# The first expert's tokens picked and the last expert's rows summed by slot matrices on TensorE, in a two-layer MoE inference step

### What does this kernel compute?

```python
def moe_ffn(h, w_router, b_router, w1, w3, w2):
    s = jax.nn.sigmoid((h @ w_router).astype(jnp.float32))
    sb = s + b_router.astype(jnp.float32)
    grp = sb.reshape(sb.shape[:-1] + (N_EXPERT_GROUPS, EXPERTS_PER_GROUP))
    gsel = jnp.argmax(lax.top_k(grp, TOP_K)[0].sum(-1), axis=-1)
    in_group = (jnp.arange(N_EXPERTS) // EXPERTS_PER_GROUP) == gsel[..., None]
    _, idx = lax.top_k(jnp.where(in_group, sb, NEG_INF), TOP_K)
    wsel = jnp.take_along_axis(s, idx, axis=-1)
    wsel = wsel / jnp.sum(wsel, axis=-1, keepdims=True)
    gates = jnp.sum(jax.nn.one_hot(idx, N_EXPERTS, dtype=jnp.float32) * wsel[..., None], axis=-2).astype(h.dtype)
    hid = jax.nn.silu(jnp.einsum('bnd,edf->bnef', h, w1)) * jnp.einsum('bnd,edf->bnef', h, w3)
    return jnp.einsum('bnef,efd->bnd', hid * gates[..., None], w2).astype(h.dtype)
# in each layer: x = x + g2 * moe_ffn(modulate(x, norm2, sh2, sc2), ...)
```

### What was edited?

- A matrix `counted` (in every row the slot numbers 0 to 127) is made by one matmul. For each token tile, `pick` (128 x 128) is 1 where the token's place is in expert 0's block. Ten matmuls with `pick` and `h2` build expert 0's rows in PSUM (`tokens0`), and VectorE and ScalarE copy them to `hs`. Expert 0's load from `h_d` is left for later rounds.
- Expert 1's block is loaded after the scatters, behind expert 0's `tokens`; the transfer of expert 1's weights no longer waits for expert 0's block.
- `last_rows` holds the gate where a token's place is in expert 15's block. Five transposes turn it into `last_slots`, and ten matmuls (`combine_last`) add expert 15's rows from SBUF. The gather waits for the stores of experts 0 to 14 alone; places of expert 15 read rows of zeros, which stand in expert 15's block of `y_d`; expert 15's rows are no longer stored.
- The gate diagonals are made by ScalarE inside the round. The next layer's first `wN` load waits until two tiles' gathers have landed.
- Once, in layer 0, the blocks of later rounds of experts 0 and 15 are zeroed by two DMAs.

```diff
...
         normf_row = view(at_a, D)
+        pick = view(at_a + D, TT, P)
+        counted = view(at_a + D + TT * P, P)
+        last_rows = view(at_v, TT, P)
+        last_slots = view(at_v + TT * P, TT * P)
         y_1st = [view(at_d + 2 * D + t * D, D) for t in range(TL)] + [view(at_a + SLOT, D)]
...
         h_d = nc.dram_tensor("expert_in", (NE * N_TOK, D), F32, kind="Internal").ap()
-        y_d = nc.dram_tensor("expert_out", (NE * P + P, D), F32, kind="Internal").ap()
+        y_d = nc.dram_tensor("expert_out", (NE * P, D), F32, kind="Internal").ap()
...
-            return h_d.rearrange("(e r p) d -> e r p d", e=NE, r=ROUNDS)[bass.ds(e, 1), bass.ds(r, 1)]\
-                .rearrange("a b p d -> (a b p) d")
+            return h_d.rearrange("(n p) d -> n p d", p=P)[bass.ds(e * ROUNDS + r, 1)].rearrange("a p d -> (a p) d")
...
+                        if l and n == 0:
+                            wait(sp, yg_in[1], sp.snap(turns, min_val=1, max_val=10) * 32)
                         if l == 0 and n < 4:
...
                     load_down(0, 0, 0)
-                    wait(sp, hs_first[0], sp.snap(done, min_val=0, max_val=160) + 16)
                     if l + 1 < DEPTH:
...
                                    .rearrange("a h c k -> (a h) c k")).then_inc(tab_in.sem, 16)
+                wait(pool, hs_first[0], pool.snap(turns, min_val=0, max_val=10) * 16 + 16)
                 pool.dma_start(masks, A["c_masks"]).then_inc(bias_in.sem, 16)
...
                     pool.dma_start(w_r[:, :, 0:NE], A["w_router"].rearrange("(k p) e -> p k e", p=P)).then_inc(router_in, 16)
-                    pool.dma_start(y_d[NE * P:NE * P + P, :], zeros).then_inc(spare_zeroed, 16)
+                    pool.dma_start(y_d[(NE - 1) * P:NE * P, :], zeros).then_inc(spare_zeroed, 16)
                 wait(pool, tab_in.sem, tab_in.at(l, 16 * GRID_H))
...
+                if l == 0:
+                    for e in EDGES:
+                        pool.dma_start(h_d.rearrange("(e r p) d -> e r p d", e=NE, r=ROUNDS)[e, 1:],
+                                       y_d[(NE - 1) * P:NE * P, :].unsqueeze(0).broadcast_to((ROUNDS - 1, P, D)))\
+                            .then_inc(later_zeroed, 16)
                 def mod_row(g, half, c):
...
                 wait(pool, slots_zeroed.sem, slots_zeroed.at(l, 16))
+                wait(pool, later_zeroed, 16 * len(EDGES))
                 wait(pool, h2_ready.sem, h2_ready.at(l, TL))
...
-                        for b in range(2):
-                            wait(pool, ys_out[b], base * 8 + NE * 8)
+                        wait(pool, ys_out[0], base * 8 + NE * 8)
+                        wait(pool, ys_out[1], base * 7 + NE * 7)
                         wait(pool, back_ready, pool.snap(turns, min_val=0, max_val=10) + 1)
...
             pe.sem_inc(ys_high, CREDIT)
+            pe.sem_inc(hs_first[0], 16)
             pe.wait_ge(cond_ready, 1)
...
                 modulation_ahead(3)
+                mm(acquire(pe, l, "count")[:, 0:P], ones, before, start=True, stop=True).then_inc(psum_full, 1)
                 copied(pe, l, ("xT", TL))
...
                 mm(out[:, 0:32], ones, r_prev.rearrange("p a b -> p (a b)"), start=True, stop=False, skip_group_check=True)
+                def pick_tokens(t):
+                    out = place(l, "tokens0")
+                    pe.wait_ge(picked.sem, picked.at(l, 1 + t // TL))
+                    if t < TL:
+                        pe.wait_ge(h2_ready.sem, h2_ready.at(l, t + 1))
+                    else:
+                        pe.wait_ge(h2_shifted.sem, h2_shifted.at(l, 1))
+                    for n in range(2):
+                        ins = mm(out[:, n * 512:(n + 1) * 512], pick[:, t, :], h2[:, t, n * 512:(n + 1) * 512],
+                                 start=(t == 0), stop=(t == TL), skip_group_check=True)
+                    return ins
                 modulation_ahead(4, 0, 5, 6, 7)
...
                     pe.sem_inc(psum_full, 1)
+                else:
+                    acquire(pe, l, "tokens0")
+                    for t in range(3):
+                        pick_tokens(t)
                 pe.wait_ge(mask_ready.sem, mask_ready.at(l, 2))
...
                 if l + 1 < DEPTH:
+                    acquire(pe, l, "tokens0")
+                    for t in range(3):
+                        pick_tokens(t)
                     copied(pe, l, ("ada", l + 1))
...
                     ins.then_inc(psum_full, 1)
+                pick_tokens(3)
+                pick_tokens(4).then_inc(psum_full, 1)
...
-                def first_tokens(base, e):
+                def first_tokens(base, turn, e):
                     pe.wait_ge(hs_first[e], base + 16)
+                    pe.wait_ge(head_squares, turn * TT + TT)
                     tokens_of(base, e, e)
...
-                def combine(base, turn, t):
-                    pe.wait_ge(yg_in[t], base * 2 + 32)
+                def last_columns(base, turn):
+                    pe.wait_ge(last_picked, turn + 1)
+                    pe.wait_ge(hsT_ready, base * 2 + NE * 2)
+                    for t in range(TT):
+                        ins = tr(ps[:, t * P:(t + 1) * P], last_rows[:, t, :], ident)
+                    ins.then_inc(last_full, 1)
+                def combine_last(base, turn, t):
+                    if t == 0:
+                        pe.wait_ge(last_ready, turn + 1)
+                        pe.wait_ge(ys_low, base + NE + CREDIT)
+                        pe.wait_ge(ys_high, base + NE + CREDIT)
                     if t >= 3:
                         pe.wait_ge(combine_read, turn * TT + (CREDIT + t - 2))
+                    lo = combine_at(l, t)
+                    for n in range(2):
+                        mm(ps[:, lo + n * BANK:lo + (n + 1) * BANK], last_slots[:, t * P:(t + 1) * P],
+                           ys[:, 1, n * BANK:(n + 1) * BANK], start=True, stop=False, skip_group_check=True)
+                def combine(base, turn, t):
+                    pe.wait_ge(yg_in[t], base * 2 + 32)
+                    pe.wait_ge(diag_ready, turn + 1)
                     lo = combine_at(l, t)
...
                             ins = mm(ps[:, lo + n * BANK:lo + (n + 1) * BANK], gate_diag[:, a * TT + t, :],
-                                     y_a[:, n * BANK:(n + 1) * BANK], start=(a == 0), stop=(a == 1), skip_group_check=True)
+                                     y_a[:, n * BANK:(n + 1) * BANK], start=False, stop=(a == 1), skip_group_check=True)
                     ins.then_inc(combine_full, 1)
...
                     pe.wait_ge(routed.sem, routed.at(l, 1))
-                    pe.wait_ge(diag_ready.sem, diag_ready.at(l, 1))
                     pe.sem_inc(passed, 1)
...
                         for e in range(2):
-                            first_tokens(base, e)
+                            first_tokens(base, turn, e)
                             up(base, e, e)
...
                                 up(base, 2 * i + 2 + b, b)
-                        for b in range(2):
-                            hidden(base, NE - 2 + b, b)
-                            down(base, NE - 2 + b, b)
+                        hidden(base, NE - 2, 0)
+                        down(base, NE - 2, 0)
+                        hidden(base, NE - 1, 1)
+                        last_columns(base, turn)
+                        down(base, NE - 1, 1)
+                        for t in range(3):
+                            combine_last(base, turn, t)
                         for t in range(3):
...
                         for t in range(3, TT):
+                            combine_last(base, turn, t)
                             combine(base, turn, t)
...
                 mixed_columns(4)
+                act.activation(counted, filled(act, l, "count")[:, 0:P], ACT.Copy).then_inc(bank_of(l, "count"), 1)
                 logits_copy(1)
                 logits_exp(1)
+                act.activation(hs[:, 0, 512:1024], filled(act, l, "tokens0")[:, 512:1024], ACT.Copy)\
+                    .then_inc(bank_of(l, "tokens0"), 1)
...
                     act.wait_ge(dn_full, base + e + 1 + CREDIT)
-                    act.wait_ge(ys_out[b], base * 8 + (e - b) * 8)
+                    act.wait_ge(ys_out[b], base * (8 - b) + (e - b) * 8)
                     lo = (4 + 2 * b) * BANK
                     act.activation(ys[:, b, 512:1024], ps[:, lo + 512:lo + 1024], ACT.Copy).then_inc(ys_high, 1)
+                def stored(base, e, b):
                     act.wait_ge(ys_high, base + e + 1 + CREDIT)
...
                         act.wait_ge(ahead_used.sem, ahead_used.at(l, KD))
-                    for a in range(2):
-                        for t in range(TT):
-                            ins = act.activation(gate_diag[:, a * TT + t, :], ident, ACT.Copy, scale=gates[:, a, t:t + 1])
-                    ins.then_inc(diag_ready.sem, 1)
                     act.sem_inc(passed, 1)
...
                         base = act.snap(done, min_val=0, max_val=160)
```

(92 more changed lines are left out.)

### What did one profiled run look like?

The page is one execution under the profiler, slowest core; times in us unless marked ns, Lnnn a source line. Parts: engine busy times, 40 slices in busy tenths (PEclk is TensorE's granted clock), DMA queues, the critical chain, the costliest instruction groups (busy, mean ns, idle before and its releaser), DMA issues.

```text
span 1242.2 us, 13254 instructions
## 1 busy us (share of the span) xinstructions
PE 1109.8 (89%) x4194; PEld 594.5 (48%) x4194; DVE 503.0 (40%) x1200; ACT 269.6 (22%) x627; POOL 252.1 (20%) x334
## 2 busy tenths in 40 slices
PE   4899999898996799999499999989999659999956
PEld 0456766454442444444145576645544324444422
DVE  0225553774236223333151535466623613333325
ACT  0311122453011111111041112145501111111101
POOL 1543101530223100000243510053112310000012
PEclk9899999999998899999699999999999769999987
DMA  9859312894216899998756841178300588999945
GB/s 346 325 145 375 101 35 87 315 363 156 95 34 247 311 360 368 368 368 284 262 189 216 335 148 65 36 280 328 103 18 0 196 325 308 361 370 375 345 138 201
DMA packets 63557, 288.26 MB, mean 232 GB/s; under 512 B 9504, under 2 KB 10656, under 8 KB 47632
## 3 DMA queue, kind: packets, MB, share of 16 engines
q1 hardware_dynamic: 33344, 190.87, 41.7%
q0 software_dynamic: 22672, 74.81, 17.6%
q10 hardware_dynamic: 7488, 21.92, 4.5%
HBM read 236.12 MB, written 53.84 MB: 233 GB/s over the span
## 4 chain that ended last, share of the span: by engine, by line
PE 81%; DMA 8%; DVE 4%; POOL 3%; issue 3%; ACT 1%; SPq 0%; ACTq 0%; POOLq 0%; DVEq 0%
PE ps L1544 17%; PE ps L1121 12%; PE ps L1421 11%; PE ps L1563 9%; PE ps L1089 4%; PE ps L1082 4%; DMA arena<-in_w 3%; PE ps L1575 2%; PE ps L1356 2%; PE ps L1035 2%; PE ps L1386 2%; DMA arena<-in_x_all 2%; PE ps L1533 2%; PE ps L1366 2%; POOL expert_in L949 1%
## 5 line engine op out<-in xcount | busy, mean ns | idle before, releaser
L1544 PE MATMUL ps<-arena 128*128 128x512 f32 x512 | 231.3, 606 | 8.2 <-DMA arena<-in_w 6.4
L1544 PEld LDWEIGHTS ps<-arena 128*128 128x128 f32 x512 | 99.3, 195 | 133.6 <-issue 131.1
L1121 PE MATMUL ps<-arena 128*128 128x320 f32 x560 | 156.7, 432 | 0.0
L1421 PE MATMUL ps<-arena 128*128 128x512 f32 x320 | 140.4, 594 | 2.4 <-issue 2.4
L1121 PEld LDWEIGHTS ps<-arena 128*128 128x128 f32 x560 | 105.0, 190 | 42.6 <-issue 1.0
L2536 DVE COPY arena<-ps 128x512 f32<-128x512 f32 x32 | 22.1, 691 | 243.2 <-PE ps L1533 243.2
L1563 PE MATMUL ps<-arena 128*128 128x512 f32 x256 | 115.4, 594 | 4.6 <-issue 4.6
L1421 PEld LDWEIGHTS ps<-arena 128*128 128x128 f32 x320 | 59.5, 190 | 74.7 <-issue 74.7
L981 POOL DMA_DIRECT2D arena<-expert_in x28 | 14.9, 532 | 290.8 <-PE ps L1533 286.7
L1563 PEld LDWEIGHTS ps<-arena 128*128 128x128 f32 x256 | 46.1, 190 | 51.3 <-issue 51.3
L1575 PE MATMUL ps<-arena 128*128 128x512 f32 x80 | 41.0, 676 | 27.8 <-DMA arena<-expert_out,back_i 27.8
(11 more groups left out here) (288 smaller groups left out, 1442.4 us busy)
## 6 DMA issues: line engine op xcount, KB each, us to landing
arena<-in_w SPq DMA_DIRECT2D x96, 1024.0 KB, 10.3
arena<-in_w_ada SPq DMA_DIRECT2D x48, 1024.0 KB, 6.9
expert_in<-arena POOLq DMA_DIRECT2D x2, 8192.0 KB, 27.8
expert_out<-arena ACTq DMA_DIRECT2D x32, 512.0 KB, 8.2
arena<-expert_in POOLq DMA_DIRECT2D x28, 512.0 KB, 10.4
arena<-in_w_t SPq DMA_DIRECT2D x10, 1024.0 KB, 15.0
arena<-in_w_out SPq DMA_DIRECT2D x8, 1024.0 KB, 5.9
arena<-mod_rows POOLq DMA_DIRECT2D x16, 512.0 KB, 9.9
```

Of the source, the lines that this page charges most:

```text
L1121: ins = mm(out[:, 0:HALF], lhs[:, k, :], rhs[:, k, :], start=(first and k == 0), stop=(last and k == 3), skip_group_check=True)
L1421: ins = mm(out[:, n * 512:(n + 1) * 512], yT[:, k, t * P:(t + 1) * P], w[k // 2][:, k % 2, n * 512:(n + 1) * 512], start=(k == 0), stop=(k ...
L1544: ins = mm(out, hsT[b][:, k, :], w[:, k, :], start=(k == 0), stop=(k == KD - 1))
```

### How long did it take before?

| what | value |
|---|---|
| median of 3 runs | 1241.68 us |
| the profiled execution's own time / its span | 1243.88 us / 1242.2 us |
| mean granted clock of TensorE | 0.955 of full speed |
| TensorE matmul busy | 1109.8 us (89%) |
| VectorE / ScalarE / GpSimd busy | 503.0 / 269.6 / 252.1 us |
| DMA | 288.26 MB, mean 232 GB/s |
| DMA rate in the slices within the expert loops | 360 to 375 GB/s |
| the last expert's store on the chain, layer 0 / layer 1 | 7.91 us / 2.67 us |
| the gather's first tile on the chain, layer 0 / layer 1 | 5.58 us / 5.26 us |
| end of the last expert's last matmul to the start of `combine`, layer 0 / layer 1 | 599.4 to 616.04 us / 1199.15 to 1210.22 us |
| start of expert 1's `up`, layer 0 / layer 1 | 422.61 us / 1020.71 us |
| the first sixteen matmul records of `combine` in layer 1 | 10.06 us |

### Did it help?

The edit saved 1.4% of the run time.

The changed kernel took 1223.15 us (median of 4 runs, 1220.66 to 1224.39) against 1240.2 us for the kernel before: a ratio of 0.9859, 95% interval 0.9839 to 0.9879, so 17 us faster.

A forecast was written before the change was run, and what follows sets the result against it. TensorE was taken as the last wait nearly everywhere, idle for transfers around the expert loops. Entries 18 us, exits 10 and 5 us, less 3 us of new work, made 30 us saved: 1212 us, range 1200 to 1230 us.

The forecast's parts named there:

- Entry of layer 1: Start of layer 1's experts: expert 1's `up` starts 9 us earlier, as in layer 0, 18 us in both layers.
- Entry of layer 0: Start of layer 0's experts: expert 0's `up` some 4 us earlier, expert 1's at about 414 us, 9 us saved.
- partly in idle time: At each layer's entry: picking adds ten float32 matmuls, 8.6 us, part of them while TensorE would stand idle.
- The scatters did slow down beside the weights: At the entry: scatters slow against weight transfers; with held-up rank matmuls and late narrow weights, about 1246 us.
- Exit of layer 0: Behind layer 0's experts: combine starts some 10 us earlier, last two tiles cost 3.4 us, first three save 3: about 10 saved.
- The weights' own risk: Behind two gathers: narrow weights arrive after TensorE needs them; with slow scatters and held-up rank matmuls, about 1246 us.
- Exit of layer 1: Behind layer 1's experts: the store was only 2.67 us there, so about 5 us saved.
- New work: Across the kernel: new vector and zeroing work and late narrow weights cost perhaps 3 us.

### Why the prediction came out as it did

The main cause of the measured 17 us is that the round trips through DRAM left TensorE's path at both edges of the expert loop. With expert 0's rows loaded again behind the scatter, and expert 1's weights behind them, the kernel took 1234.67 us; with expert 15's rows stored and gathered again it took 1229.82 us; the change took 1223.15 us and the kernel before 1238.9 to 1240.2 us. Two other parts count as much. Without the wait that holds the next layer's narrow weights back the kernel took 1230.29 us. And with the zeroing of the later rounds' blocks issued 113 us later it took 1216.0 us, so at its place the zeroing took back 5 to 7 us. These figures overlap and do not add up.

The forecast was 1212 us, faster; the direction was right, and the gain of some 28 to 30 us was too large. Its terms, one by one, on the profiled spans (1242.2 us before, 1222.0 us after). An entry is the stage from a layer's last residual add to the third expert's `up`, an exit the stage behind the last expert's `down`.

- **Entry of layer 1, 9 us forecast, 9.5 us measured.** The scatter, the load of expert 0's rows (3.53 us) and the late issue of expert 1's weights (15.47 us) left the chain, and the picks of three tiles, 5.4 us, filled a wait of 4.9 us. Expert 1's `up` started 9.0 us earlier and took 7.13 us in place of 8.82 us; then expert 2's `up` waited 1.2 us for its weights. The agreement is in part luck: expert 0's `up` started 6.4 us earlier, where 4 us was forecast, and the step from it to expert 1's `up` took 10.6 us, where 9 us was forecast. With expert 0's rows loaded from DRAM again, 6.8 us of the 9.5 us were lost.
- **Entry of layer 0, 9 us forecast, 4.4 us measured: this term was mis-sized.** The prediction had expert 0's `up` start some 4 us earlier and expert 1's `up` 9 us behind it. Counted from the last residual add, expert 0's `up` started 2.9 us earlier (at 26.7 us, before at 29.5 us). The picks were put "partly in idle time", but in layer 0 the program has them behind the next layer's modulation and the rank matmuls, and all 8.7 us of them lie on the chain; then 3.0 us passed from the last pick to the first transpose, where the copy of the rows takes 0.7 us. Expert 1's `up` came 11.9 us behind and not 9 us, for expert 0's sixteen records took 10.18 us (8.6 to 8.8 us in three other executions) against 7.13 us for the next sixteen. They had been slow before the change too (9.53 us), which the sum left out. The granted clock was 1.00 in the 3 us ahead of the transposes, in which TensorE stood idle, and 0.72 from 413.6 to 425.8 us, so part of that stretch ran at 1.2 GHz and part at 2.4 GHz. The scatters did slow down beside the weights, as the prediction feared (median landing 9.8 us, before 4.9 us), but nothing on the chain waited for them.
- **Exit of layer 0, 10 us forecast, 10.0 us measured, but on a condition that the prediction counted on the wrong side.** It credited the sums with expert 15's rows from SBUF and the earlier store, and held the wait of the next layer's narrow weights for two gathers for a cost. (The rows that it names do not show the 5.5 us between the last two experts; by the trace expert 14's last matmul ended at 593.80 us and expert 15's at 599.38 us.) Without the late narrow weights, the whole exit of layer 0 saved 1.2 us only, since expert 14's store took 9.54 us beside the weight loads and the gathers waited for it. With the late narrow weights and none of the new sums it saved 5.9 us. Together they save 10.0 us. The weights' own risk did not come true: they were issued from 613.1 us on, and no wait for them shows at 632.25 us, where TensorE needs them.
- **Exit of layer 1, 5 us forecast, 5.0 us measured.** The last store was 2.67 us there. With expert 15's rows stored and gathered again the stage took 43.05 us, as before (43.07 us). Part of the saving is the clock: before, TensorE stood idle for 11 us ahead of `combine`, whose records then took 0.63 us each (10.06 us for sixteen, granted clock 0.69 from 1210 to 1220 us); after, it has no such wait, and they took 0.43 us each (10.30 us for twenty-four, granted clock 1.00).
- **New work, 3 us forecast, 7.9 us measured for the zeroing alone: this term was mis-sized, by its place.** The zeroing of the later rounds' blocks, 4.2 MB from DRAM to DRAM, was part of "New vector and zeroing work". It was issued at 214 us, ahead of the second modulation's weights, whose median landing rose to 21.8 us from 6.8 us before; TensorE waited 5.6 us at once for one of them and lost 7.9 us in all. The same transfers issued at 327 us, where the DMA engines are idle, cost nothing on the chain, and that kernel took 1216.0 us. The late narrow weights stood in the same term as a cost and were a gain.

The forecast of 30 us against the 20.2 us of the spans is thus 4.6 us at layer 0's entry, 4.9 us in the zeroing and 1.5 us that had passed before the zeroing was issued, with 1.2 us given back by small gains elsewhere. The 1.5 us may be no work of the change: the same point of the program was reached at 208.62 to 210.29 us in the profiled executions of six kernels, and the changed kernel's is the latest of them. The medians lie 17 us apart, 3 us less than these two executions.

### What carries over to other kernels?

When a wait is to be filled with new work, look in each layer whether the engine is idle there: in the changed kernel's profile the same ten matmuls lay off the chain in layer 1 and on it in full in layer 0. Price the first matmuls behind a wait at the clock that the trace shows there: expert 0's `up` took 9.53 us before the change and 10.18 us after, not 6.87 us. A transfer that nobody waits for soon still has a price when it shares the DMA engines with one that TensorE waits for within microseconds; place it where the DMA rate is near zero. And a store that ends a phase should not be issued beside the next phase's loads if a gather waits for it: in layer 0 holding the loads back by two gathers was worth 5.9 us alone, taking the last store away 1.2 us alone, and both together 10.0 us.

### What did the runs show of the hardware?

- A 512 KB store took 2.6 us alone and 9.54 us when the issue of 3.8 MB of loads from another engine had begun 0.83 us before it.
- Zeroing 4.2 MB from DRAM to DRAM raised the rate in the stretch from 288 to 356 GB/s and still raised the median landing of 1 MB weight loads from 5.0 to 21.8 us (20.2 to 21.0 us in three other kernels): the total rate does not show who is served.
- Between straight code and the expert loop TensorE stood for 2.8 to 3.1 us in both layers of the four kernels with the picks. In the changed kernel the two copies of expert 0's rows end 0.8 us into it in layer 0 and 1.1 us in layer 1; the profile shows no cause for the rest. The program reads the number of rounds into a register and enters a loop there; that this is the cause was not tested.
